# Unused identity products on TensorE at the stage borders of an encoder layer

**Profile.** How to read it: one execution, slowest core, us unless ns; L and a number is a source line. 1 busy time by engine, 2 the same in 40 slices (tenths; PEclk the granted TensorE clock), 3 DMA queues, 4 the chain that set the end, 5 groups by cost and what they waited for, 6 DMA issues and landing times.

```text
span 1822.7 us, 30848 instructions
## 1 busy us (share of the span) xinstructions
PE 1716.9 (94%) x10662; PEld 1570.5 (86%) x10662; DVE 1187.8 (65%) x2312; ACT 1031.7 (57%) x2030; POOL 411.9 (23%) x563
## 2 busy tenths in 40 slices
PE   6999999799999989996499999999999999999994
PEld 6789798689999978885499999999999999999993
DVE  4442433277777864237587777787777877778776
ACT  4433333278888982121266666676666766666665
POOL 1222302244455542220101111001110111100113
PEclk9999999899999999997699999999999999999997
DMA  7556635554544734233667778677777777776784
GB/s 230 126 161 185 184 111 150 150 164 145 145 139 135 206 114 139 104 115 136 223 219 256 264 240 271 244 252 259 246 259 245 253 265 248 235 257 241 262 290 189
DMA packets 203609, 367.08 MB, mean 201 GB/s; under 512 B 39183, under 2 KB 64783, under 8 KB 202959
## 3 DMA queue, kind: packets, MB, share of 16 engines
q1 hardware_dynamic: 190268, 320.92, 52.1%
q0 software_dynamic: 13248, 44.96, 9.5%
HBM read 321.67 MB, written 50.45 MB: 204 GB/s over the span
## 4 chain that ended last, share of the span: by engine, by line
PE 47%; DVE 3%; ACT 1%; POOL 1%; issue 0%; DMA 0%; DVEq 0%; ACTq 0%; POOLq 0%
PE psum L1946 21%; PE psum L1948 10%; PE psum L1965 3%; PE psum L1967 3%; PE psum L1969 3%; PE psum L1966 3%; PE psum L1968 3%; DVE weight_parts L1640 1%; PE psum L1934 1%; PE psum L1931 1%; DVE raw_weights L1696 1%; ACT weight_parts L1819 0%; DVE top_at L1308 0%; DVE affT L1310 0%; ACT xT_e L1851 0%
## 5 line engine op out<-in xcount | busy, mean ns | idle before, releaser
L1946 PE MATMUL psum<-x_parts,weight_parts 128*128 128x384 f32 x2048 | 586.3, 360 | 4.1 <-DVE x_parts L1683 4.1
L1948 PE MATMUL psum<-x_parts,weight_parts 128*128 128x192 f32 x2048 | 513.9, 251 | 0.0
L1640 DVE TENSOR_TENSOR weight_parts<-raw_weights,weight_parts 128x1024 fp32r<-128x1024 f32 x384 | 451.3, 1219 | 69.5 <-ACT weight_parts L1819 69.5
L1819 ACT ACTIVATE weight_parts<-raw_weights 128x1024 fp32r<-128x1024 f32 x384 | 382.8, 1055 | 28.1 <-PE psum L1969 16.4
L1948 PEld LDWEIGHTS psum<-x_parts,weight_parts 128*128 128x128 f32 x2048 | 392.7, 192 | 0.6
L1946 PEld LDWEIGHTS psum<-x_parts,weight_parts 128*128 128x128 f32 x2048 | 386.1, 189 | 5.0 <-DVE x_parts L1683 4.2
L552 PE MATMUL psum<-x_hi,w_parts 128*128 128x512 f32 x624 | 193.7, 390 | 1.6 <-DVE kS L419 1.6
L1576 POOL DMA_INDIRECT x<-y_p,index x15 | 24.1, 1608 | 640.5 <-DVE y_s L1691 640.5
L1846 ACT ACTIVATE h_parts<-up_sum 128x192 fp32r<-128x192 f32 x128 | 46.6, 364 | 173.6 <-DVE up_sum L1655 173.6
L1143 PE MATMUL psum<-w_o_parts,mixed_parts 128*128 128x512 f32 x576 | 139.1, 398 | 4.3 <-DVE w_o_parts L1234 4.3
L779 POOL TENSOR_TENSOR logits_da<-logits_da 128x512 f32<-128x512 f32 (+1 forms) x96 | 103.8, 1103 | 170.8 <-DVE logits_da L863 170.8
(11 more groups left out here) (204 smaller groups left out, 3109.3 us busy)
## 6 DMA issues: line engine op xcount, KB each, us to landing
raw_weights<-in_w_gate SPq DMA_DIRECT2D x32, 2048.0 KB, 7.8
raw_weights<-in_w_up SPq DMA_DIRECT2D x32, 2048.0 KB, 8.6
raw_weights<-in_w_down SPq DMA_DIRECT2D x32, 2048.0 KB, 8.4
mixed<-in_w_in SPq DMA_DIRECT2D x96, 256.0 KB, 4.1
q_parts<-q SPq DMA_DIRECT2D x192, 128.0 KB, 2.8
bias_da<-da_rows SPq DMA_DIRECT2D x32, 512.0 KB, 4.0
q<-mixed POOLq DMA_DIRECT2D x96, 128.0 KB, 3.0
mixed<-in_x SPq DMA_DIRECT2D x12, 512.0 KB, 5.4
```

The source lines that it names most:

```text
L1640: dve.tensor_tensor(part_half(u, 1, half), src, part_half(u, 0, half).bitcast(F32), ALU.subtract).then_inc(split, 1)
L1819: act.activation(part_half(u, 0, half), src, ACT.Copy).then_inc(rounded, 1)
L1946: pe.matmul(out.rearrange("p (h n) -> p h n", h=2), w[:, 0, k, cols], x_parts[:, k, :, :], start=(k == 0), stop=False)
L1948: mm = pe.matmul(out[:, 0:SLOTS], w[:, 1, k, cols], x_parts[:, k, 0, :], start=False, stop=(k == KT - 1))
```

**Old kernel.**

| | before |
|---|---|
| median of 3 runs | 1823.3 us (1823.22 to 1824.35) |
| profiled execution, its time | 1824.56 us |
| span of the profile | 1822.7 us |
| mean granted TensorE clock | 0.973 |
| TensorE busy (PE) | 1716.9 us, 94% |
| VectorE busy (DVE) | 1187.8 us, 65% |
| ScalarE busy (ACT) | 1031.7 us, 57% |
| GpSimd busy (POOL) | 411.9 us, 23% |
| share of TensorE in the chain that ended last | 47% |
| share of VectorE in that chain | 3% |

**Computes.**

```python
def encoder_layer(x, ...):
    h = rmsnorm(x, norm1)
    proj = jnp.matmul(h, w_in)
    ...
    out_a = diff_attention(da_q, da_k, da_v, rel_bias[:, :DA_HEADS], lam, lambda_init, subln_g)
    out_b = windowed_gqa(wa_q, wa_k, wa_v, rel_bias[:, DA_HEADS:], sink)
    mixed = jnp.concatenate([out_a, out_b], axis=-1)
    x = x + jnp.matmul(mixed, w_o)
    x = x + expert_choice_moe(rmsnorm(x, norm2), w_router, w_gate, w_up, w_down)
    return x

def expert_choice_moe(x, w_router, w_gate, w_up, w_down):
    ...
    cap = CAPACITY_FACTOR * n_tok // N_EXPERTS
    aff = jax.nn.softmax(jnp.matmul(xt, w_router).astype(jnp.float32), axis=-1)
    gate, idx = lax.top_k(aff.T, cap)
    xg = xt[idx]
    h = jax.nn.silu(jnp.einsum('ecd,edf->ecf', xg, w_gate)) * jnp.einsum('ecd,edf->ecf', xg, w_up)
    y = jnp.einsum('ecf,efd->ecd', h, w_down) * gate[..., None].astype(x.dtype)
    out = jnp.zeros_like(xt).at[idx.reshape(-1)].add(y.reshape(-1, D))
    return out.reshape(B, S, D)
```

**Change tried.** A new function issues n products of the 128 x 128 identity with itself into a PSUM bank whose content nobody reads. It is called at eleven places of TensorE's program: twice before the first projection products, at the end of attention, at the beginning of the output projection, three times in the last router tiles, in each remaining top-k round, and three times between the lists and the first expert. The products signal no semaphore. They stand in TensorE's program order like any other product.

```diff
+def keep_busy(pe, p, b, n):
+
+
+    for _ in range(n):
+        pe.matmul(bank(p, b, P), p.ident[:, :], p.ident[:, :], start=True, stop=True)
...
                     if c == 0:
+                        keep_busy(pe, p, 5, 16)
                         transpose_x(0, 0)
+                        keep_busy(pe, p, 5, 18)
                         transpose_x(0, 1)
...
                 rounds(pe, step)
                 tail(step)
+                keep_busy(pe, p, 0, 5)
...
                     if there(u):
+                        if not there(t):
+                            keep_busy(pe, p, 0, 8)
                         pe.wait_ge(normed, u + 1)
...
                     if there(u):
+                        if not there(t):
+                            keep_busy(pe, p, 0, 6)
                         pe.wait_ge(hT_ready, 2 * u + 2)
...
                     if there(v):
+                        if not there(v + 1):
+                            keep_busy(pe, p, 0, 5)
                         pe.wait_ge(aff_ready, v + 1)
...
+                keep_busy(pe, p, 7, 14)
                 pairs(pe, step, 2)
...
             def _(pe):
+                for rows, k in TOP_ROUNDS_LEFT:
+                    pe.wait_ge(p.top_removed, k)
+                    keep_busy(pe, p, 5, 8)
                 pe.wait_ge(p.top_removed, CAP_P // 8)
...
+                keep_busy(pe, p, 5, 4)
                 pe.wait_ge(tokens_step, 5)
...
                 pe.wait_ge(tokens_ready, 1)
+                keep_busy(pe, p, 5, 40)
                 transpose_rows(0)
+                keep_busy(pe, p, 5, 14)
```

**Predicted.** TensorE was taken to set the time nearly everywhere, starting at its lower clock behind borders. Gains of 7.2 + 2.0 less 0.6 us gave 8.6 us, so about 1815 us, range 1811 to 1820 us.

**After the run.** New time over old: 0.9978, so close to no change.

| | before | after |
|---|---|---|
| median | 1823.65 us (14 runs, beside those of after) | 1819.53 us (14 runs, 1817.57 to 1821.4) |
| ratio to before | | 0.9978, 95% interval 0.9971 to 0.9986 |
| profiled execution | 1824.56 us | 1818.16 us |
| mean granted TensorE clock | 0.973 | 0.989 |
| TensorE busy | 1716.9 us | 1754.2 us |

The kernel became 0.22% faster, about 4 us (2.6 to 5.3 us by the interval), inside the predicted range of 1811 to 1820 us, and a little less than half of the predicted 8.6 us. The two profiled executions lie 6.4 us apart; their executions vary by some 4 us, so this pair alone overstates the gain.

What follows compares the result with a forecast made beforehand.

Steps and rivals of the forecast that it cites:

- the tail (from the last router tile through the first expert), 2.0 + 2.4 us: Between routing and experts, short pieces at full clock save 2 us; the first expert, after 4.09 us of idling, gains 2.4 us.
- the short pieces between routing and experts: List transposes, 1.23 us of row transposes and their neighbours: links of a serial chain, estimated 2 us less at full clock.
- the extra products fit: Eight products take 1.95 us in top-k rounds of 2.4 us; forty take 9.8 us in 11.50 us of idling; barely fit.
- The feared way to a slower kernel: Products at half clock, 0.46 us each: forty take 18.5 us, delaying the first expert's row transposes some 8 us; about 1831 us.
- the start's 2.4 us: First projection products: 2.4 us gained at full clock, reaching the end because TensorE stays busy behind them.
- another border: Start of the output projection, near 681.5 to 686.3: 2.4 us lost at half clock, the same taken for the first projection products.
- the border of attention and output projection, 2.4 - 0.6 = 1.8 us: Output projection at full clock gains 2.4 us; the five products ending attention may delay the next block by about 0.6 us.
- 4.8 us at half rate: Output projection begins near 681.5 at clock 0.50, full clock only near 686.3: 4.8 us at half rate, 2.4 us lost.
- the predicted 0.6 us: End of attention: the five extra products may hold up the next block by about 0.6 us.

**Why half of the predicted gain came.**

Eight traces are compared here: one of the kernel before, two of the change, and one each of five kernels that keep only some of its extra products.

**What the gain is.** Before the change TensorE's granted clock was at its lower level, 0.50 (1.2 GHz), from about 847 to 901 us: while it sat idle between router and experts, and into the first expert. The extra products filled that idle time and brought the granted clock to 1.00 (2.4 GHz) there, and this stretch alone gives the measured outcome: with only the products from the last router tile to the first expert kept, the kernel took 1817.87 us against 1823.61 us, 6.0 us faster (3.8 to 8.2 us), where the whole change brought 4 us (2.6 to 5.3 us). The Trainium skill, page "TensorE: Matmul & The Clock Gate", section "Part 1: The HAM clock gate", says that "the default state is throttled, and activity releases the throttle". By that rule work without a use is as good as any, and the trace agrees: at 895 to 900 us the clock (third number from the end) was 0.50 before and is 1.00 after:

```profile
895.00:900.00 5.00, 4.45 (x17) 4.45 (x18) 2.77 (x3) 0.60 (x1) 0.00 (x0) 0.50 0.50 162
```

```profile
895.00:900.00 5.00, 5.00 (x37) 5.00 (x36) 2.98 (x4) 3.88 (x6) 0.00 (x0) 1.00 1.02 384
```

**Right: the tail (from the last router tile through the first expert), 2.0 + 2.4 us.** The prediction took 2.0 us off the short pieces between routing and experts, and 2.4 us off the first expert. From the router's transpose of affinities ahead of the last tile (844.72 us before, 842.79 us after) to the first expert product the three traces without these products take 50.77 us on average and the five with them 48.69 us: 2.1 us. Most of that is one piece that the prediction only lumped with the others: the last tile's routing product, for which VectorE waited ahead of the remaining top-k rounds. It took 3.60 us before and 1.96 us after:

```profile
850.51 3.60 PE L1170 MATMUL psum<-w_r,hT 128*128 128x16 f32 x16 [1.39 <-DVE hT L1291]
```

```profile
848.59 1.96 PE L1184 MATMUL psum<-w_r,hT 128*128 128x16 f32 x16 [0.93 <-DVE hT L1308]
```

From the first expert product to the last the means are 900.15 and 897.65 us: 2.5 us.

**Right with a remainder: the extra products fit.** An fp32 product of 128 columns cost 0.24 us at full clock, as read off the profile. Eight of them take 2.05 us inside each top-k round of 2.30 us, with 0.25 us of idling left, and the forty end 1.07 us before the gathered rows land. The feared way to a slower kernel, the products themselves at half clock, did not come up for the forty, but it did on a small scale: in two of the five traces with these products the clock fell to 0.50 ahead of the first expert, the fourteen products there took 4.76 and 5.02 us in place of 3.39, and the first expert product came 0.4 and 0.7 us after its operand was ready.

**Wrong: that the start's 2.4 us would reach the end.** The prediction argued that TensorE stays busy behind the first tiles, so that what is won there is kept, and it took the 2.4 us over from another border. The products before the first projection tiles won 0.85 us on average in the third tile (1.7 us between the two profiled executions of before and after), and nothing of it can be seen at the first attention product, 0.45 us later on average in the four traces with them, with a scatter of over 2 us in each group. The place is the border from the second chunk of tokens to the third. There ScalarE takes up the next weights only when the program's waits for the stores of q and for the slab of weights have ended. With the products at the start it sat idle for 1.99 to 2.95 us in four traces, without them for 1.05 to 1.47 us in four. A head start is not the whole reason: one of the four traces with the products had won nothing in the third tile (21.78 us) and waited longest. These are the lines of before and after from ScalarE's and TensorE's timelines (start, duration, instructions, idle time before and its releaser):

```profile
233.10 1.91 ACT L476 ACTIVATE w_parts<-mixed 128x2048 fp32r<-128x2048 f32 x1 [1.26 <-issue]
...
237.71 0.39 PE L552 MATMUL psum<-w_parts,x_hi 128*128 128x256 f32 x1 [1.97 <-DVE V L438]
```

```profile
231.45 1.91 ACT L483 ACTIVATE w_parts<-mixed 128x2048 fp32r<-128x2048 f32 x1 [1.99 <-issue]
...
236.07 0.39 PE L559 MATMUL psum<-w_parts,x_hi 128*128 128x256 f32 x1 [2.71 <-DVE V L445]
```

TensorE reached the border earlier and waited longer, 2.71 us against 1.97. In this pair 1.6 us of the lead survived, and so the pair alone misleads; over the eight traces the wait is 3.1 us with the products at the start and 1.9 us without, and a mean lead of 1.9 us ahead of it is 0.7 us behind it. The rest goes with the clock: in all four traces with the products at the start it fell to 0.50 within about 2 us behind that wait, in one of the four without them. But the products at the start did not add this loss. Of the other three traces without them, two lost the clock at the border from the first chunk to the second, where none of the four with them did (that is most of how the lead had grown from 0.85 to 1.9 us), and one lost it at neither. So in these eight traces the products at the start changed the border at which the clock fell more than whether it fell. Taking the products at the start out of the change made the kernel no slower: it took 1817.56 us, against 1819.86 us with them on the same chip (ratios to before 0.9970 and 0.9979, with half-widths of 0.0012 and 0.0009). Why that wait ends later against TensorE's work when these products are there stays open; "issue" in the lines means that the profile shows nothing that ScalarE waited for, and the stores are known from the program alone. Nor does the start hold its clock each time: VectorE's next rows came 2.33 us after the last extra product in the trace with 21.78 us, and the clock fell just behind.

**Mis-sized: the border of attention and output projection, 2.4 - 0.6 = 1.8 us.** The step read 4.8 us at half rate as 2.4 us lost. The clock was 1.00 after, as forecast, but the term that VectorE sets was left out: at full clock TensorE catches up with one unit of the output weights that VectorE has not yet split. TensorE's rows of after:

```profile
680.86 7.06 PE L1153 MATMUL psum<-w_o_parts,mixed_parts 128*128 128x512 f32 x30 [0.21 <-DVE w_o_parts L1251]
688.65 9.82 PE L1153 MATMUL psum<-w_o_parts,mixed_parts 128*128 128x512 f32 x42 [0.73 <-DVE w_o_parts L1251]
```

VectorE's sixth unit and GpSimd's work in the same trace:

```profile
685.17 3.43 DVE L1251 TENSOR_TENSOR w_o_parts<-V,w_o_parts 128x1024 fp32r<-128x1024 f32 x1
```

```profile
684.08 3.44 POOL L1126 TENSOR_TENSOR mixed_parts<-mixed,mixed_parts 128x1024 fp32r<-128x1024 f32 x1 [8.71 <-ACT mixed_parts L1203]
```

The usual unit takes VectorE 1.22 us, less than the 1.4 us in which TensorE uses one up at full clock, so that this rate would not hold TensorE. The sixth took 3.43 us, beside a GpSimd instruction of 3.44 us that splits the second tile's input, and was ready at 688.60 us; TensorE went on at 688.65 us. It is as long in all eight traces (3.41 to 3.44 us), with GpSimd's instruction beside it each time, but at half clock TensorE needed it later and did not wait. That GpSimd's instruction is what lengthens it was not tested alone. The transposes behind the 72 products of the first one and a half tiles now start 17.5 us after the first of them in place of 18.7 us, with 0.73 us of waiting among them. The five products at the end of attention held the next block up by 0.65 us, as the predicted 0.6 us had it. From the last attention transposes to the next transposes the stretch took 23.64 us on average in three traces without the products and 22.92 us in four with all of them: 0.7 us gained in place of 1.8. With the products at this border alone the kernel took 1822.8 us against 1823.61 us, which can't be told from no change.

**The sum.** By the traces the parts are 4.6 us (from the last router tile through the experts), 0.7 us (border of attention and output projection) and -0.45 us (start, not to be told from none): 4.9 us, inside the 2.6 to 5.3 us that was measured. The two profiled executions alone show 6.4 us. Such luck is of the size of the terms: in another execution of the same change the clock fell at 851 us, in spite of the products, and the path from the router's transpose ahead of the last tile to the transposes of the lists took 29.4 us in place of 28.4.

**What to carry to other kernels.**

Keeping TensorE at work through idle stretches pays where TensorE or its short products are themselves the next link of a serial chain, as between the router and the experts here; at a border where another engine delivers one operand after the other, look first for when each of them lands, the slowest above all, since full clock only moves the wait. Follow an early gain to the next wait that ends by a transfer before counting it, and look whether the longer wait lets the clock fall there. When the terms are 1 to 2 us and executions differ by 4 us, measure each group of calls alone.

**What the runs showed of the hardware.**

The clock does not fall after the same idle time each time. In the kernel before it fell behind a wait of 1.97 us at the second border (0.60 on average from 239 to 240 us), and stayed at 1.00 behind a wait of 2.64 us at the first border. One program can show both. In one execution of the change the stretch behind the last tile's routing product ran at 1.00, in another at 0.50:

```profile
852.00:854.00 2.00, 1.95 (x10) 1.45 (x8) 0.40 (x2) 0.47 (x4) 0.00 (x0) 0.50 0.00 0
```

This is a window of the second profiled execution of the change, behind an idle gap of 0.93 us and with extra products on both sides; in the first, 850 to 855 us has 1.00. The Trainium skill, page "TensorE: Matmul & The Clock Gate", section "Part 1: The HAM clock gate", says that the moment at which the clock rises varies from run to run, and the traces agree: in the four kernels without products at the start, which are the same program up to there, the third tile's transposes came between 20.99 and 21.91 us. The profile's clock at the very start is not to be trusted: it shows 1.00 for the first 20 us of the kernel before, while eight transposes took 1.97 us there and 1.03 us at 21.89 us.
